# Moving side work between two stages of attention in a fused diffusion layer

### What does this kernel compute?

```python
# modulation rows (part of c's projection), used after attention
mod_l = (silu_c @ ada_w[li] + ada_b[li])[:, None, :]
# grouped-query attention
s = jnp.einsum('bkgqd,bksd->bkgqs', qblk, k).astype(jnp.float32) * scale
p = jax.nn.softmax(s, axis=-1).astype(v.dtype)
o = jnp.einsum('bkgqs,bksd->bkgqd', p, v)
# differential attention: two maps of one head
p = jax.nn.softmax(s, axis=-1)
w = (p[:, :, 0] - lam * p[:, :, 1]).astype(v.dtype)
o = jnp.einsum('bhqs,bhsd->bhqd', w, v)
# after it
out_l = jnp.concatenate([ya_l, yb_l, yc_l], axis=-1) @ w_out
```

### What was edited?

The turns of a head are placed at listed steps; before, they took the first steps by a formula. Rows 0 to 7 are made during grouped-query heads 0 to 3, two each, with two buffers for the partial rows; before, they were made during differential heads 0 to 2. All eight parts of w_out are split during the grouped-query heads (before, four of them in the last differential head and a half). The last step of the ratio is a tensor_scalar with two scalars, for a scalar_tensor_tensor. In differential units ScalarE copies the pieces of steps 0 and 2, for 1 and 3.

```diff
-        rpart = sb("rpart", [P, 512], F32, p2)
+        rpart = sb("rpart", [P, 2, 512], F32, p2)
...
+        HOST_STEPS = {0: (), 2: (2, 7), 4: (2, 4, 7, 12), 5: (2, 4, 7, 9, 12), 8: (0, 2, 4, 5, 7, 9, 10, 12), 10: (0, 1, 3, 4, 5, 6, 8, 9, 10, 11)}
...
-            hosts += [(h, r * 13 // max(len(mine), 8)) for r in range(len(mine))]
+            hosts += [(h, HOST_STEPS[len(mine)][r] if h >= 0 else r) for r in range(len(mine))]
...
-        ROWS = {GH: ((0, 4, 6), (1, 11, 13), (2, 17, 19)), GH + 1: ((3, 4, 6), (4, 11, 13), (5, 17, 19)), GH + 2: ((6, 4, 6), (7, 11, 13))}
-        SPLITS = (8, 10, 12, 14, 4 * (GH + 2) + 3, 4 * (GH + 3), 4 * (GH + 3) + 1, 4 * (GH + 3) + 2)
+        ROWS = {h: ((2 * h, 3, 7), (2 * h + 1, 13, 17)) for h in range(4)}
+        SPLITS = (8, 10, 12, 14, 20, 22, 24, 26)
...
-        BY_ACT = ((0, 2, 4), (1, 3))
+        BY_ACT = ((0, 2, 4), (0, 2))
...
-                if n:
-                    dve.wait_ge(a2["rowv_out"], 16 * n)
-                dve.tensor_copy(rpart[:, :], ps[:, bank(slot), :]).then_inc(a2["dve_free"], 1)
+                if n >= 2:
+                    dve.wait_ge(a2[f"rowv_out{n % 2}"], 16 * (n // 2))
+                dve.tensor_copy(rpart[:, n % 2, :], ps[:, bank(slot), :]).then_inc(a2["dve_free"], 1)
...
-                dve.scalar_tensor_tensor(out=CC[:, q % 8:q % 8 + 1], in0=SS[:, q % 8, 0:1], scalar=lam[:, 5:6], in1=RC[:, q % 8, 1:2],
-                                         op0=ALU.mult, op1=ALU.mult).then_inc(a2["c_d"], 1)
+                dve.tensor_scalar(CC[:, q % 8:q % 8 + 1], SS[:, q % 8, 0:1], lam[:, 5:6], RC[:, q % 8, 1:2], ALU.mult, ALU.mult).then_inc(a2["c_d"], 1)
```

More of the change, by code:

```diff
@@ L555, in build @@
         a2 = {n: sem(n) for n in (
-            "rowv_out", "adab_in", "row_in0", "row_in1", "wo_in0", "wo_in1", "wo_hi", "wo_lo", "bc_rdy", "lam_e",
+            "rowv_out0", "rowv_out1", "adab_in0", "adab_in1", "row_in0", "row_in1", "wo_in0", "wo_in1", "wo_hi", "wo_lo", "bc_rdy", "lam_e",
             "raw_in", "k0_in", "rep_d", "pt_full", "hi_d", "dve_free", "act_free", "sq_d", "ssq_d", "sg_d", "s_mm", "mx_d", "es_d", "e_d", "c_d", "sc_d", "add_d",
@@ L742, in load_bias @@
                 sp.wait_ge(a2["dve_free"], free_count(slot_part[n]))
-                sp.dma_start(rpart[1:2, :], A["adab_rows"][:, n * 512:(n + 1) * 512]).then_inc(a2["adab_in"], 16)
+                sp.dma_start(rpart[1:2, n % 2, :], A["adab_rows"][:, n * 512:(n + 1) * 512]).then_inc(a2[f"adab_in{n % 2}"], 16)
             def store_row(n):
                 sp.wait_ge(a2["dve_free"], free_count(slot_sum[n]))
-                sp.dma_start(rowv_dram[:, n * 512:(n + 1) * 512], rpart[0:1, :]).then_inc(a2["rowv_out"], 16)
+                sp.dma_start(rowv_dram[:, n * 512:(n + 1) * 512], rpart[0:1, n % 2, :]).then_inc(a2[f"rowv_out{n % 2}"], 16)
             def load_wo(half):
@@ L784, in _ @@
                 i += len(mine) + len(after)
-            sp.wait_ge(a2["rowv_out"], 16 * NROW)
+            for q in range(2):
+                sp.wait_ge(a2[f"rowv_out{q}"], 16 * NROW // 2)
         @block.gpsimd
@@ L960, in row @@
                 dve.wait_ge(a2["pt_full"], slot + 1)
-                dve.tensor_scalar(rpart[0:1, :], ps[0:1, bank(slot), :], 1.0 if n in (4, 5) else 0.0, None, ALU.add).then_inc(a2["dve_free"], 1)
+                dve.tensor_scalar(rpart[0:1, n % 2, :], ps[0:1, bank(slot), :], 1.0 if n in (4, 5) else 0.0, None, ALU.add).then_inc(a2["dve_free"], 1)
             def turn_lo(r):
@@ L1074, in row_sum @@
                 slot = slot_sum[n]
-                pe.wait_ge(a2["adab_in"], 16 * (n + 1))
+                pe.wait_ge(a2[f"adab_in{n % 2}"], 16 * (n // 2 + 1))
                 slot_wait(slot)
-                pe.matmul(ps[0:32, bank(slot), :], sel[:, :], rpart[:, :], start=True, stop=True).then_inc(a2["pt_full"], 1)
+                pe.matmul(ps[0:32, bank(slot), :], sel[:, :], rpart[:, n % 2, :], start=True, stop=True).then_inc(a2["pt_full"], 1)
             def turn(r):
```

### What does the profiler show before the change?

One profiled execution on the slowest core, in us unless ns is written; L12 is line 12 of the kernel. 1 busy time (PEld: TensorE's weight loads), 2 busy tenths in 40 slices (PEclk: granted clock), 3 DMA queues, 4 the chain that ended last, 5 costly groups with the idle time before them and its releaser, 6 DMA issues. The chain is left out here.

```text
span 1557.3 us, 21334 instructions
## 1 busy us (share of the span) xinstructions
PE 1281.8 (82%) x6616; PEld 959.7 (62%) x6616; DVE 936.4 (60%) x1322; ACT 751.2 (48%) x1241; POOL 360.1 (23%) x338
## 2 busy tenths in 40 slices
PE   7798798889999988777877699942799999999930
PEld 1575576757676665444445477742688888888830
DVE  0828875255555556676777444546553458789827
ACT  0435552156666666776768301102442346678612
POOL 0320402032000001444546522221011111112104
PEclk9999899989999999898999699865899999999975
DMA  8410201150000000232210132214653679899924
GB/s 346 134 55 34 64 36 60 36 199 8 8 8 10 1 16 1 70 109 87 99 54 1 55 143 95 82 54 162 245 177 106 222 242 332 325 345 397 332 45 198
DMA packets 68694, 194.34 MB, mean 125 GB/s; under 512 B 26352, under 2 KB 29424, under 8 KB 56464
## 3 DMA queue, kind: packets, MB, share of 16 engines
q1 hardware_dynamic: 62112, 169.77, 29.0%
q0 software_dynamic: 6512, 23.66, 6.4%
HBM read 163.05 MB, written 30.36 MB: 124 GB/s over the span
## 5 line engine op out<-in xcount | busy, mean ns | idle before, releaser
L981 DVE TENSOR_REDUCE NB<-ps 128x1 f32<-128x1280 f32 x128 | 190.6, 1489 | 105.8 <-PE ps L1104 63.8
L1123 PE MATMUL ps<-ident,EX 128*128 128x128 f32 x960 | 146.7, 286 | 28.1 <-POOL EX L818 4.7
L1123 PEld LDWEIGHTS ps<-ident,EX 128*128 128x128 f32 x960 | 113.3, 147 | 58.5 <-issue 37.9
L1563 DVE TENSOR_TENSOR wlo<-wraw,whi 128x1024 fp32r<-128x1024 f32 x112 | 133.4, 1225 | 22.4 <-ACT whi L1663 16.4
L1797 PE MATMUL ps<-whi,xTh 128*128 128x512 f32 x352 | 140.6, 399 | 4.8 <-DVE xTl L1727 4.8
L1663 ACT ACTIVATE whi<-wraw 128x1024 fp32r<-128x1024 f32 x112 | 117.9, 1060 | 43.0 <-PE ps L1797 30.2
L1797 PE MATMUL ps<-whi,xTl 128*128 128x512 f32 x352 | 138.4, 393 | 0.0
L1797 PE MATMUL ps<-wlo,xTh 128*128 128x512 f32 x352 | 138.3, 393 | 0.0
L883 ACT ACTIVATE EX<-ps,NB 128x1024 f32<-128x1024 f32 x96 | 107.0, 1115 | 1.1
L481 PE MATMUL ps<-whi,xhi 128*128 128x512 f32 (+1 forms) x224 | 90.8, 405 | 12.8 <-POOL wlo L244 12.7
L899 ACT ACTIVATE wt<-ps 128x512 f32<-128x512 f32 x128 | 76.0, 594 | 50.3 <-PE ps L1123 49.0
(11 more groups left out here) (280 smaller groups left out, 2884.0 us busy)
## 6 DMA issues: line engine op xcount, KB each, us to landing
wraw<-in_wexp SPq DMA_DIRECT2D x84, 1024.0 KB, 9.8
wraw<-in_w_in SPq DMA_DIRECT2D x32, 256.0 KB, 3.9
row_h<-in_ada_w SPq DMA_DIRECT2D x4, 2048.0 KB, 8.6
row_l<-in_ada_w SPq DMA_DIRECT2D x4, 2048.0 KB, 8.1
adar<-in_ada_w SPq DMA_DIRECT2D x2, 3072.0 KB, 18.0
xraw<-in_xT SPq DMA_DIRECT2D x4, 1280.0 KB, 20.9
row_l<-in_w_out SPq DMA_DIRECT2D x2, 2048.0 KB, 12.6
xt<-in_x SPq DMA_DIRECT2D x8, 512.0 KB, 3.5
```

What stands on the lines that cost most here:

```text
L981: dve.tensor_reduce(NB[:, t % 4:t % 4 + 1], flat[:, T:2 * T] if t % 2 else flat[:, 0:T], AX.X, ALU.max, negate=True).then_inc(a2["mx_d"], 1)
L1123: mm = pe.transpose(ps[:, bank(slot), b * 256 + a * P:b * 256 + (a + 1) * P], EX[:, (2 * n + a) % 4, kt * P:(kt + 1) * P], ident[:, :])
L1563: eng.tensor_tensor(wlo4[:, u, :], wraw4[:, u, :], whi4[:, u, :].bitcast(F32), ALU.subtract).then_inc(a4[name], 1)
```

### How fast was the old version?

| | before |
|---|---|
| time, median of 3 | 1564.28 us (1563.23 to 1566.56) |
| time of the profiled execution | 1559.1 us |
| its span | 1557.3 us |
| TensorE matmul busy | 1281.8 us (82%) |
| VectorE busy | 936.4 us (60%) |
| ScalarE busy | 751.2 us (48%) |
| GpSimd busy | 360.1 us (23%) |
| attention stage, about | 320 to 884 us |
| of it, differential units, about | 612 to 884 us |

### What did the forecast say?

TensorE was taken to set the pace in the grouped-query heads, and the loop from scores to exponential, no single engine, in the differential heads. Terms 22 - 16 - 1 - 4 - 1 = 0 left 1564 us, range 1551 to 1577.

### Did it help?

The kernel now needs 0.89% more time.

| | before | after |
|---|---|---|
| time, median | 1565.42 us (4 runs, 1563.23 to 1566.97) | 1578.94 us (4 runs, 1577.69 to 1580.96) |
| ratio to before, 95% interval | | 1.0089 (1.0070 to 1.0107) |
| time of the profiled execution | 1559.1 us | 1578.07 us |
| its span | 1557.3 us | 1576.2 us |
| TensorE / VectorE / ScalarE / GpSimd busy | 1281.8 / 936.4 / 751.2 / 360.1 us | 1299.7 / 927.0 / 750.8 / 362.3 us |

The kernel is 13.5 us slower. I therefore compare stages inside the traces, and whole times by medians.

A forecast was written before the change was run, and what follows sets the result against it.

The forecast's parts named there:

- Spreading the turns: Differential heads, whose loop sets the pace: the 28 turns stay and are only spread, -1 us.
- Rows into the grouped-query heads: Grouped-query heads: eight rows' products and sums take 24 us of TensorE, nearly all exposed, idle hides perhaps 2: +22 us.
- Rows out of the differential heads: Differential heads: row work and its VectorE copies leave, part was hidden; half of 33 us for turns and rows: -16 us.
- The way to the slower side: Differential loop had mostly hidden row work: 8 us back, TensorE pays 22, new ratio still waits; about 1576 us; slower 0.36.
- The ratio's step: Differential loop: a one-tensor form may escape the slowdown under GpSimd's additions; a third of the possible 11 us, -4 us.
- The copies of differential units moved to other steps: Differential units: the copies change steps, not number, and even out ScalarE, -1 us.
- The splits of w_out on GpSimd: GpSimd: splits of 3.4 us each stand ahead of the next addition, before which it still idles 1.2 to 1.8 us: 0.

The follow-up runs named there:

- E1a: Not a follow-up run: a buffer in the timeline of before, which ScalarE writes and GpSimd's addition reads.

### Why was the prediction wrong?

It said no change, 1564 us, from a sum of five terms; measured were 1578.9 us, 13.5 us slower. Term by term:

- **Spreading the turns (the side work that prepares the next head's queries and keys), sized at -1 us: the step that failed.** Its reason was that the turns stay and are only spread, and it looked at the differential heads alone (it counted 28 there; there are 30, and the new list moves nine of them, by one step each). The list also moves 26 of the 27 turns that grouped-query heads host, by one to eight steps, where TensorE sets the pace. With the new steps alone the kernel took 1577.8 us for 1562.8, and with the old steps put back in the grouped-query heads alone the changed kernel took 1564.9 us, where it had taken 1578.9.

  The main cause of the outcome is this: 19 of those turns now stand at the third step of a unit, right ahead of the turning back of an output. That work needs the turn's PSUM bank, which is free only after a copy on ScalarE (0.60 us) and one on VectorE (0.69 us), and TensorE has 0.44 us of other work in between; with the new steps alone it waits 1.1 us each time in eight cases of the last four grouped-query heads. With the turns of a head that hosts two moved one step earlier, ahead of the products with V, that head took 34.4 us, for 36.0 at the third step and 35.0 as a pair before the change. The whole kernel then took 1568.6 us, 5.7 more than before; there the head of eight turns and the differential heads still had the change's steps, and this rest isn't taken apart.

  In the differential heads no gain is seen either: with the new steps alone, eleven units took 195.4 us for 191.1, although six waits of the same kind, 14.4 us in total, were gone there; others, of the turns themselves, had come in their place.
- **Rows into the grouped-query heads, sized at +22 us: too small.** With only the eight rows and the splits of w_out moved, a row cost 3.8 us there, not 2.75. Product and sum are the 2.97 us that the prediction added up, and 0.6 us more is two waits of TensorE for a bank that VectorE still copies a row's part or sum from; nothing was hidden.
- **Rows out of the differential heads, sized at -16 us: too small as well.** They gave back 23.0 us in eleven of the twelve units that had hosted turns or rows, and it can be some 4 us more, as the one trace of before is of an execution that far below the median. The base of this term was misread too: the first additions of the first differential unit and of the thirteenth start at 617.50 and 822.91 us before the change, so twelve units take 205.4 us, 17.1 each, and not 198; turns and rows together then cost about 41 us, and half of that is 21. That the two errors are of opposite sign is luck: the rows' net, forecast as +6 us, was +3.2 us by medians (ratio 1.0023, 1.0005 to 1.0041). The way to the slower side that the prediction named put 1576 us, near the outcome, but by rows that had mostly been hidden and gave back only 8 us, and this is refuted: engines that are each busy 72 to 81% of the time still formed a chain, and taking a row with 2.97 us of TensorE's work out of it gave back 2.9 us or more.
- **The ratio's step, sized at -4 us: right.** With the new form alone 3.2 us were gained by medians (1559.6 for 1562.8; interval 0.01% to 0.36%). The reason held too: the old form took 0.22 us while GpSimd was idle and 0.42 to 1.03 us while it added or subtracted, the new one 0.27 us always.
- **The copies of differential units moved to other steps, sized at -1 us: the wrong sign, if anything.** Moved alone, +2.2 us by medians, with an interval of -0.02% to +0.29%. Why isn't shown; in that trace the differential units were 4.1 us longer.
- **The splits of w_out on GpSimd, sized at 0: right where they went.** With them there, the last four grouped-query heads took 157.1 us for 157.2. In the last differential head GpSimd now idles 5.3 us ahead of an addition where it had idled 1.2 to 1.8. What their leaving gave there wasn't measured by itself; before, three of them had made a step of the ratio last 0.42 to 1.03 us.

The parts measured alone add up to 3.2 + 15.0 - 3.2 + 2.2 = 17.2 us, the change as a whole to 13.5, so they don't simply add. With the old steps in the grouped-query heads the rest of the change is +2.0 us, measured in one kernel. So the sum of the other terms came out near by errors that cancelled, and the one term left was the outcome. It went wrong in where the prediction looked: the list names host steps by the number of turns, and four of its five non-empty entries are used by grouped-query heads.

### What carries over to other kernels?

When small work is put into an engine's order between two banks that are used by turns, ask what comes two places behind it: that work needs the bank back. Put it where enough work that needs neither bank follows, and count the copies that free the bank as a chain, here two engines one after the other (0.60 and 0.69 us). Even spacing is no aim of its own: 26 turns of the grouped-query heads put to other steps, 19 of them to the one ahead of an output, and nine more moved by a step in the differential heads, cost 15 us here. And for every entry of a table that the change rewrites, ask which stage uses it, the one where TensorE sets the pace first.

### What did the hardware show?

VectorE's last step of the ratio, one column of 128 with two inputs in SBUF, took 0.22 us in the 13 cases in which GpSimd did nothing, and 0.42 to 1.03 us in the 19 in which GpSimd was adding or subtracting. In each of the 19 it ended within 0.03 us of the end of GpSimd's instruction. The form with one input and two scalars took 0.272 to 0.274 us in all 32 cases, 16 of them under the same additions. The timeline of before, one unit's slow case:

```profile
683.00 0.22 DVE L989 SCALAR_TENSOR_TENSOR CC<-SS,lam,RC 128x1 f32<-128x1 f32 x1
...
686.07 3.04 POOL L818 TENSOR_TENSOR EX<-EX,E1a 128x256 f32<-128x256 f32 x2 [5.66 <-ACT E1a L889]
...
688.11 1.02 DVE L989 SCALAR_TENSOR_TENSOR CC<-SS,lam,RC 128x1 f32<-128x1 f32 x1
```

The additions end at 689.11 us, the step at 689.13. The Trainium skill, page "SBUF — State Buffer", section "Who interferes with whom", says that a VectorE instruction with two SBUF inputs contends with a GpSimd instruction that reads SBUF, and one with at most one SBUF input, outside the modes that use two ports, does not. The traces agree in both halves, with the 1.02 and the 0.27 us.

The Trainium skill, page "PSUM — Partial Sum Buffer", section "Engine vs sequencer instructions", says that matmuls start and complete in program order. The trace of after agrees: the four matmuls of a turning back wait for the turn's bank until 542.31 us, and the scores behind them in the program start at 542.75 us.

The granted clock was 1.00 through the first seven grouped-query heads before and after, and at their end the changed kernel was already 38.2 us behind (583.26 and 621.44 us); with the new steps alone, a head of two turns took its 1.0 us more at a clock of 1.00. So the clock is not the cause of that. In the last grouped-query head it was 0.96 before, 0.90 after and 0.93 with the new steps alone; how much of that head's 51.8 us after, for 45.1 before, is the clock's isn't measured. In the differential heads it was 0.91 from 680 to 720 us before and 0.89 after.
